# Slot 0's down product placed ahead of slot 1's gate product, with its weights fetched third

### Which function is being tuned?

```python
# 16 experts, D_EXPERT = 512; each token goes to 2 experts of one group
s = sigmoid(t @ router_w)
...
out = zeros_like(t)
for e in range(N_EXPERTS):
    he = silu(t @ w_gate[e]) * (t @ w_up[e])
    out = out + gates[:, e:e + 1] * (he @ w_down[e])
```

### Which lines change?

Down weights of the first expert are issued third, ahead of the second expert's gate weights; the second expert's up and down weights are issued behind the loads of the rows of slots 1 and 2. TensorE's order becomes gate(0), up(0), turn of hidden rows 0, first unit of down(0), turn of slot 1's rows, rest of down(0), gate(1), turn of slot 2's rows, up(1), and then the loop from slot 2 on, in its old order. ScalarE and VectorE have the pieces of slot 1 written out in that order, and the counts of units are adjusted.

```diff
@@ -423,18 +423,17 @@
         sp.wait_ge(rows_mm, 6)
         for i in range(2):
             load_expert(sp, i, 0, 0, None)
-
-        for i in range(2):
-            sp.wait_ge(exp_loaded[i], 16)
-            load_expert(sp, i, 1, 1, None)
+        sp.wait_ge(rows_mm, 8)
+        load_expert(sp, 2, 0, 0, None)
+        sp.wait_ge(exp_loaded[0], 16)
+        load_expert(sp, 0, 1, 1, None)
         sp.wait_ge(scattered, 16 * 2 * NT)
         sp.wait_ge(x_slotT_mm, 1)
         sp.dma_start(y_slot[:, :], slots_in[P:2 * P, :]).then_inc(second_loaded, 16)
         sp.dma_start(x_slot[:, :], slots_in[2 * P:3 * P, :]).then_inc(x_slot_loaded, 16)
-        sp.wait_ge(rows_mm, 8)
-        load_expert(sp, 2, 0, 0, None)
-        sp.wait_ge(exp_loaded[2], 16)
-        load_expert(sp, 2, 1, 1, None)
+        for i in (1, 2):
+            sp.wait_ge(exp_loaded[i], 16)
+            load_expert(sp, i, 1, 1, None)
         sp.wait_ge(slots_known, 1)
         m = sp.value_load(slot_tab[0:1, TAB_N:TAB_N + 1], min_val=NE - 2, max_val=MAX_SLOTS - 2)
 
@@ -462,7 +461,16 @@
         fetch_over(0, 0, *first)
         sp.wait_ge(lo_ready, 2 * RING)
         fetch_over(1, 0, *first)
-        with sp.Fori(1, m) as j:
+        sp.wait_ge(lo_ready, 3 * RING)
+        fetch_over(2, 0, *first)
+        store_y(sp, 0)
+        second = next_of(1)
+        sp.wait_ge(lo_ready, units_before(1) + RING)
+        fetch_over(0, 1, *second)
+        load_slot(3)
+        sp.wait_ge(lo_ready, units_before(1) + 2 * RING)
+        fetch_over(1, 1, *second)
+        with sp.Fori(2, m) as j:
             before, now = next_of(j - 1), next_of(j)
             sp.wait_ge(lo_ready, units_before(j) + RING)
             fetch_over(0, j, *now)
@@ -504,7 +512,9 @@
     def units_before(j):
 
 
-        return 0 if isinstance(j, int) and j == 0 else j * WUNITS - RING
+        if isinstance(j, int) and j < 2:
+            return j * WUNITS
+        return j * WUNITS - RING
 
     def raw_unit(b, u):
 
@@ -715,7 +725,7 @@
 
         def this_up(j):
 
-            if isinstance(j, int):
+            if isinstance(j, int) and j == 0:
                 b = 0
                 act.wait_ge(exp_loaded[1], 16)
             else:
@@ -725,7 +735,11 @@
                 act.wait_ge(unit_used, units_before(j) + u + 1)
                 hi_unit(act, b, RING + u)
             act.wait_ge(unit_used, units_before(j) + RING)
-            if isinstance(j, int):
+            if isinstance(j, int) and j == 0:
+                act.wait_ge(exp_loaded[2], 16)
+                for u in range(2):
+                    act.wait_ge(unit_used, RING + u + 1)
+                    hi_unit(act, 0, 2 * RING + u)
                 act.wait_ge(scattered, 16 * 2 * NT)
             else:
                 act.wait_ge(hid_ready, j + 1)
@@ -755,7 +769,7 @@
             act.wait_ge(exp_loaded[0], fetched)
             for u in us:
                 if isinstance(j, int):
-                    act.wait_ge(unit_used, RING + u + 1)
+                    act.wait_ge(unit_used, (2 * RING, units_before(1) + RING)[j] + u + 1)
                 else:
                     act.wait_ge(unit_used, units_before(j) + 2 * RING + u + 1)
                 hi_unit(act, b, u)
@@ -769,11 +783,26 @@
             act.wait_ge(y_slot_stored, 16 * (j + 1))
             act.activation(y_slot[:, :], z[:, 1024:2048], ACT.Copy).then_inc(y_slot_kept, 1)
 
+        def first_down_hi(us):
+
+            for u in us:
+                act.wait_ge(unit_used, RING + u + 1)
+                hi_unit(act, 0, 2 * RING + u)
+
         this_up(0)
-        next_gate(0, range(RING - 1))
+        first_down_hi(range(2, RING))
+        act.wait_ge(hidT_mm, 1)
+        act.activation(hidT_hi[:, :, :], fill_ps[:, 0, :].rearrange("p (k c) -> p k c", c=P),
+                       ACT.Copy).then_inc(hidT_hi_ready, 1)
         next_x_hi(0)
-        next_gate(0, range(RING - 1, RING))
-        with act.Fori(1, m + 1) as j:
+        next_gate(0)
+        act.wait_ge(unit_used, 3 * RING)
+        act.wait_ge(y_slot_stored, 16)
+        act.activation(y_slot[:, :], z[:, 1024:2048], ACT.Copy).then_inc(y_slot_kept, 1)
+        this_up(1)
+        next_x_hi(1)
+        next_gate(1)
+        with act.Fori(2, m + 1) as j:
             this_up(j)
             last_down(j)
             next_x_hi(j)
@@ -981,7 +1010,7 @@
 
         def rest_of_up(j, us=range(RING)):
 
-            b = 0 if isinstance(j, int) else slot_expert(dve, j) % 2
+            b = 0 if isinstance(j, int) and j == 0 else slot_expert(dve, j) % 2
             for u in us:
                 dve.wait_ge(hi_ready, units_before(j) + RING + u + 1)
                 lo_unit(dve, b, RING + u)
@@ -1019,16 +1048,28 @@
 
         rest_of_up(0, range(1))
         gate_of(1, rows)
+        def rest_of_first_down(us):
+
+            for u in us:
+                dve.wait_ge(hi_ready, 2 * RING + u + 1)
+                lo_unit(dve, 0, 2 * RING + u)
+
         rest_of_up(0, range(1, RING))
-        rest_of_gate(1, range(RING - 1))
-        keep_slotT(1)
-        rest_of_gate(1, range(RING - 1, RING))
+        rest_of_first_down(range(2))
         dve.wait_ge(slots_known, 1)
         m = dve.value_load(slot_tab[0:1, TAB_N:TAB_N + 1], min_val=NE - 2, max_val=MAX_SLOTS - 2)
         dve.wait_ge(scattered, 16 * 2 * NT)
         dve.tensor_copy(zero_f[:, :], eps1[:, :]).then_inc(hid_ready, 1)
         keep_hid(0)
-        with dve.Fori(1, m + 1) as j:
+        rest_of_first_down(range(2, RING))
+        keep_split_hidT(0)
+        keep_slotT(1)
+        rest_of_gate(1)
+        rest_of_up(1)
+        keep_hid(1)
+        keep_slotT(2)
+        rest_of_gate(2)
+        with dve.Fori(2, m + 1) as j:
             rest_of_up(j)
             keep_split_hidT(j - 1)
             rest_of_down(j, range(RING))
@@ -1293,12 +1334,12 @@
             pe.wait_ge(x_slot_loaded, 16 * j)
             turn_slot(x_slot)
 
-        def split_out(j):
+        def split_out(j, first, ks=range(KF)):
 
             pe.wait_ge(y_slot_kept, j)
             pe.wait_ge(hidT_kept, j)
-            for k in range(KF):
-                pe.wait_ge(lo_ready, units_before(j) + 2 * RING + k + 1)
+            for k in ks:
+                pe.wait_ge(lo_ready, first + k + 1)
                 for c in range(2):
                     cols = slice(c * 512, c * 512 + 512)
                     acc(zb(2 + c), hidT_hi[:, k, :], w_hi[:, k, cols], start=(k == 0))
@@ -1322,20 +1363,27 @@
 
         pe.wait_ge(x_hi_ready, 1)
         half_in(0, 0)
-        half_in(0, 1, range(3))
+        half_in(0, 1)
+        turn_hid(0)
+        split_out(1, 2 * RING, range(1))
         pe.wait_ge(second_loaded, 16)
         turn_slot(y_slot)
-        half_in(0, 1, range(3, RING))
+        split_out(1, 2 * RING, range(1, KF))
+        pe.wait_ge(x_hi_ready, 2)
+        pe.wait_ge(gate_sig, 1)
+        half_in(1, 0)
+        next_slot(1)
+        half_in(1, 1)
         pe.wait_ge(slots_known, 1)
         m = pe.value_load(slot_tab[0:1, TAB_N:TAB_N + 1], min_val=NE - 2, max_val=MAX_SLOTS - 2)
-        with pe.Fori(1, m + 1) as j:
+        with pe.Fori(2, m + 1) as j:
             pe.wait_ge(x_hi_ready, j + 1)
             pe.wait_ge(gate_sig, j)
             half_in(j, 0)
             turn_hid(j - 1)
             next_slot(j)
             half_in(j, 1)
-            split_out(j)
+            split_out(j, units_before(j) + 2 * RING)
         pe.wait_ge(x_slotT_kept, m + 2)
         for t in range(NT):
             pe.wait_ge(pick_ready, t + 1)
```

### What does the profiler show before the change?

How to read it: one execution, slowest core, us unless ns; L and a number is a source line. 1 busy time by engine, 2 the same in 40 slices (tenths; PEclk the granted TensorE clock), 3 DMA queues, 4 the chain that set the end, 5 groups by cost and what they waited for, 6 DMA issues and landing times.

```text
span 791.2 us, 13118 instructions
## 1 busy us (share of the span) xinstructions
PE 741.3 (94%) x4212; PEld 567.7 (72%) x4213; DVE 573.9 (73%) x727; ACT 434.2 (55%) x486; POOL 49.6 (6%) x87
## 2 busy tenths in 40 slices
PE   1799999999999999799988899999999999999986
PEld 0377878778786877488855688888888888888642
DVE  1285573837557383975758799999999998999697
ACT  4334241433424143724345688888888888888513
POOL 3000000000000000020006700000000000000140
PEclk9999999999999999999989999999999999999999
DMA  8947295958759494610088888787999999997563
GB/s 312 354 160 231 69 339 158 364 135 296 227 204 322 159 364 173 225 31 1 1 331 359 335 337 336 292 318 298 384 396 413 410 376 407 397 403 305 213 239 133
DMA packets 95850, 213.85 MB, mean 270 GB/s; under 512 B 4618, under 2 KB 55882, under 8 KB 89683
## 3 DMA queue, kind: packets, MB, share of 16 engines
q1 hardware_dynamic: 92948, 203.07, 70.0%
q0 software_dynamic: 2880, 10.49, 3.6%
HBM read 181.56 MB, written 44.56 MB: 286 GB/s over the span
## 4 chain that ended last, share of the span: by engine, by line
PE 85%; DVE 6%; DMA 3%; SPq 2%; ACT 1%; issue 1%; POOL 0%; POOLq 0%; DVEq 0%; ACTq 0%
PE z L1156 40%; PE fill_ps L1894 21%; PE z L1894 7%; PE z L1120 6%; PE z L1932 3%; DMA w_pair<-in_sb_w_qkv 2%; SPq L1415 2%; PE z L1255 2%; PE z L1806 2%; PE fill_ps L1812 2%; PE fill_ps L1156 1%; PE fill_ps L1288 1%; PE fill_ps L1120 1%; DVE ew_a L1718 1%; DMA slots_in<-h_tok,row_i 1%
## 5 line engine op out<-in xcount | busy, mean ns | idle before, releaser
L519 DVE TENSOR_TENSOR w_lo<-exp_w,w_hi 128x1024 fp32r<-128x1024 f32 x208 | 248.5, 1223 | 28.9 <-ACT w_hi L515 27.3
L515 ACT ACTIVATE w_hi<-exp_w 128x1024 fp32r (+1 forms) x208 | 218.1, 1058 | 51.0 <-PE z L1156 50.2
L1156 PE MATMUL z<-w_hi,x_slotT_hi 128*128 128x512 f32 x288 | 117.5, 408 | 2.7 <-ACT x_slotT_hi L749 1.3
L1156 PE MATMUL z<-w_lo,x_slotT_hi 128*128 128x512 f32 x288 | 113.4, 394 | 0.0
L1156 PE MATMUL z<-w_hi,x_slotT_lo 128*128 128x512 f32 x288 | 90.6, 396 | 0.1
L1894 PE MATMUL fill_ps<-h_hi,wp_hi 128*128 128x512 f32 x192 | 77.0, 401 | 1.0 <-DVE h_lo L1644 1.0
L1894 PE MATMUL fill_ps<-h_lo,wp_hi 128*128 128x512 f32 x192 | 76.4, 398 | 0.0
L1894 PE MATMUL fill_ps<-h_hi,wp_lo 128*128 128x512 f32 x192 | 75.7, 394 | 0.0
L1578 ACT ACTIVATE ew_w<-z 128x1536 f32<-128x1536 f32 (+1 forms) x16 | 22.1, 1424 | 90.7 <-PE z L1932 90.7
L1156 PEld LDWEIGHTS z<-w_hi,x_slotT_hi 128*128 128x128 f32 x288 | 54.1, 188 | 20.5 <-DVE w_lo L519 6.1
L1156 PEld LDWEIGHTS z<-w_hi,x_slotT_lo 128*128 128x128 f32 x288 | 53.9, 188 | 13.4 <-DVE x_slotT_lo L958 0.5
(11 more groups left out here) (326 smaller groups left out, 1242.7 us busy)
## 6 DMA issues: line engine op xcount, KB each, us to landing
exp_w<-in_exp_w_gate SPq DMA_DIRECT2D x18, 2048.0 KB
exp_w<-in_exp_w_up SPq DMA_DIRECT2D x18, 2048.0 KB
exp_w<-in_exp_w_down SPq DMA_DIRECT2D x18, 2048.0 KB
ada_w<-in_ada_w SPq DMA_DIRECT2D x12, 2048.0 KB, 11.6
slots_in<-scan_start SPq DMA_DIRECT2D x7, 2048.0 KB, 13.0
w_pair<-in_sb_w_qkv SPq DMA_DIRECT2D x24, 512.0 KB, 5.4
slots_out<-y_slot SPq DMA_DIRECT2D x17, 512.0 KB, 9.0
x_slot<-slots_in SPq DMA_DIRECT2D x16, 512.0 KB, 9.0
```

What stands on the lines that cost most here:

```text
L515: act.activation(w_hi[:, u % RING, :].unsqueeze(1), raw_unit(b, u), ACT.Copy).then_inc(hi_ready, 1)
L519: dve.tensor_tensor(w_lo[:, u % RING, :].unsqueeze(1), raw_unit(b, u), w_hi[:, u % RING, :].bitcast(F32).unsqueeze(1), ALU.subtract).then_ ...
L1156: return pe.matmul(out, lhsT, rhs, start=start, stop=stop, skip_group_check=True)
```

### How fast was the old version?

| what | before |
|---|---|
| device time, median of 3 | 794.8 us (793.95 to 794.8) |
| profiled execution, its own time | 792.97 us |
| span of the profile | 791.2 us |
| TensorE busy | 741.3 us, 94% |
| VectorE busy | 573.9 us, 73% |
| ScalarE busy | 434.2 us, 55% |
| granted TensorE clock, mean | 0.988 |
| chain that ended last | 85% TensorE, 6% VectorE, 3% DMA |

### What did the forecast say?

TensorE was taken to set the time, its work unchanged, so only idle time around slots 0 to 2 counted: 7.7 us of new waits less 3.5 us of old, about 4 us more, giving 798.5 us (796.2 to 801.2).

### What happened to the run time?

The edit cost 0.98% of the run time.

The changed kernel takes 801.52 us (median of 7 runs, 799.06 to 803.85) against 794.8 us before (7 runs, 789.90 to 796.54). The ratio over all these runs is 1.0098, 95% interval 1.0079 to 1.0116; the two medians alone give 1.0085. It is slower by about 1%.

A forecast was written before the change was run, and what follows sets the result against it.

The forecast's parts named there:

- The sum, 7.7 us of new standing less 3.5 us of old: TensorE's idle time around slots 0 to 2: two new waits less the removed ones, about 4 us more.
- small gaps: In slot 1's gate product, 6.10 us long: its own short idle times go, making the loss perhaps a little less.
- 3.5 us of old waits fall away: TensorE's waits for slot 1's rows (436.4 to 438.7) and their rounding (441.3 to 442.55) vanish, about 3.5 us.
- Slot 0's hidden rows are needed at once, 4.0 us of standing: Between up(0) and down(0), TensorE idles about 4.0 us; the turn starts near 439.4, down(0) near 442.5.
- a scatter delayed by the weight loads beside it still has about a microsecond to spare: The scatter, delayed by two loads beside it, was claimed to have about a microsecond of slack.
- 3.7 us of standing ahead of slot 2's gate product: Between up(1) and gate(2), TensorE idles about 3.7 us while ScalarE and VectorE prepare slot 2's rows and first gate unit.
- The weights come in time: Expert weight loads in the new order were claimed to arrive in time; no size given.
- The strongest way to no loss, 794.0 us by hiding VectorE's pieces: VectorE's pieces fall into TensorE's running time, leaving about 1.5 and 1.2 us of new waits; chance within 0.2%: 0.12.

### Why was the prediction right in direction and its loss too small?

The forecast was 798.5 us (796.2 to 801.2), about 4 us more than before, all of it time in which TensorE stands idle. The kernel took 801.52 us, and its profiled execution was 8.2 us longer than that of the kernel before.

The main cause of the 8.2 us is that slot 0's down product now stands directly behind its up product, and slot 2's gate product directly behind slot 1's up product, so TensorE waits for operands that another product's time used to cover: it stood 2.43 + 2.51 + 3.57 = 8.51 us where it had stood 2.95 us, and the matmuls behind two of these stands ran at half the clock and lost 3.2 us. The turn of slot 3's rows, their transposing by TensorE, comes 49.84 us behind the start of slot 0's gate product, where it came after 41.62 us before.

The change lengthened a second chain as well, which ends at the same place: the load of slot 3's rows landed at 474.3 us, 1.4 us ahead of their use. So shortening TensorE's chain alone gave nothing back: with two of its waits cut together the kernel took 801.05 us, and TensorE stood 6.24 us for the rows instead. Issuing the rows earlier alone gave nothing back either (802.75 us). Both together gave 798.02 us, a ratio to the kernel before of 1.0041 (1.0020 to 1.0063), where the changed kernel has 1.0098 (1.0079 to 1.0116).

Point by point:

- **The sum, 7.7 us of new standing less 3.5 us of old.** This is the step that failed: it counted standing alone and put nothing for what TensorE does just after it has stood. The granted clock was 0.50 from 444.1 to 446.9 us and from 467.8 to 471.0 us, and the matmuls there lost 1.49 + 1.72 = 3.2 us. That is the largest part of the 4 us by which the sum fell short; the rest is 0.9 us more at slot 0's hidden rows and 0.55 us less of old waits, against 0.1 us less at slot 2's gate product and the 0.5 us of small gaps that the prediction expected slot 1's gate product to lose. With products that nobody reads put into the waits the clock stayed at 1.00 and slot 2's gate product took 5.7 us instead of 7.30. The Trainium skill, page "TensorE: Matmul & The Clock Gate", section "What's actually happening", says that the throttled clock is the default and that activity releases it. This trace agrees, since only activity was added and the 0.50 went away.
- **3.5 us of old waits fall away.** Right, a little too high. The stands for slot 1's rows and for their rounded part were 1.70 and 1.25 us, 2.95 us in all: TensorE began the third unit of slot 0's up product at 435.49 us, behind the second, and not at 435.0 us when it was ready, so its stand began later.
- **Slot 0's hidden rows are needed at once, 4.0 us of standing.** The mechanism was right; it measured 2.43 + 2.51 = 4.94 us. What failed is the assumption that a scatter delayed by the weight loads beside it still has about a microsecond to spare. Its last piece was issued at the same time (430.55 against 430.49 us), but the scatter ended at 439.56 us instead of 435.12 us, 4.4 us later. VectorE had its units done at 438.54 us, and the hidden product started only at 440.18 us, 1.6 us behind that. With one of the two 2 MB loads moved behind the scatter its tail took 4.70 us again. The Trainium skill, page "DMA: Bandwidth & Descriptors", section "Issuing engines are not separate DMA queues", says that transfers issued by GpSimd and by SyncE run on the same 16 DMA engines and interleave. The trace agrees, with 8.98 us for the tail when 4 MB of weights are issued ahead of the scatter and 4.70 us when 2 MB are.
- **3.7 us of standing ahead of slot 2's gate product.** Right: 3.57 us, and with the gate units made ahead of slot 2's rows it was 1.25 us.
- **The weights come in time.** They did, but the rows of slot 3, 0.5 MB, were not thought of. After the late scatter the loads start at 439.55 us instead of 435.12. Then the program issues the third expert's down weights and a store at 454.61 and 455.05 us and the fourth expert's gate weights at 460.90 us, the last when the gate weights before them have landed, and only then slot 3's rows, at 461.10 us. The DMA engines move 421 to 436 GB/s from 445 to 465 us, and the rows take 13.2 us; before, down weights and store stood behind them, and they took 5.3 us. So the half rate is not the whole of the miss: with the clock held at 1.00 these rows still put their turn at 48.48 us, 6.9 us later than before and not 4.
- **The strongest way to no loss, 794.0 us by hiding VectorE's pieces.** It did not come about. The pieces were not hidden, and hiding those of slot 2's gate product gave 800.01 us, held by slot 3's rows.

What is left with both chains shortened is also accounted for in the profiled execution, one of the faster runs of that kernel (796.20 us). It stands 0.85 + 2.16 + 1.25 = 4.26 us and loses 1.49 us at half rate, against 2.95 us of stands before: 2.8 us more, and its way to the turn is 44.46 - 41.62 = 2.84 us longer. Most of that is slot 0's hidden rows, which TensorE must wait for as soon as slot 0's down product stands directly behind its up product; in the old order slot 1's gate product covered them. That this remainder would vanish with the old order was not run by itself.

### What carries over to other kernels?

When an order of work is changed, follow each load that the new order delays or moves back to the place where it is used, and not the large ones alone: a load that lands 1 us ahead of its use shows no wait, but it becomes the bound as soon as the waits beside it are mended. If removing a wait gives nothing back, look for the wait that took its place, and remove both before calling either one harmless. A new stand of TensorE is to be priced with the matmuls behind it, which here added 3.2 us to 8.5 us of standing.

### What did the runs show of the hardware?

- The tail of GpSimd's scatter, from the last issue on, took 4.62 to 4.70 us in the four kernels that issue one 2 MB load between 410 us and the start of the scatter, and 8.63 to 9.23 us in the four that issue two there.
- Whether the clock falls behind a short stand isn't fixed. With the same stands of 0.85 and 2.2 us around the turn of slot 0's hidden rows, one execution ran the matmuls behind it at 0.50 at once (442.6 to 445.5 us), one kept 1.00 throughout, and one began at full rate and fell to a mean of 0.54 from 442.4 to 445.2 us while TensorE was at work. Behind a stand of 3.57 us the half rate began with the first matmul, and in another execution, behind one of 3.56 us, with TensorE at work again (1.00 from 465.0 to 465.6 us, 0.50 from 466.6 to 469.0 us). Such a stretch can move a single execution by about 1.5 us.
